# A decoder step on one core: scores of the expert search computed in blocks and kept in DRAM, their top-k placed beside the row gathers

## The chip, the cores and the metric

The kernel runs on 1 core of one Trainium2 chip. The metric is device microseconds of one execution. Before the change three runs gave 4662.03, 4676.72 and 4678.57 us; the median is 4676.72 us.

## The reference

One decoder layer on a prompt of 1024 tokens (D_MODEL 1024) and a sample group of 8 tokens. A mixer (gated linear attention and mLSTM, four heads each, merged by gates) is followed by the expert retrieval, PEER, and a last norm. All is float32. The part that matters here:

```python
h = _rmsnorm(x, norm1_g);  mix, states... = _mixer(h, ...)        # 4 heads, chunked recurrences over the tokens
x = x + mix
hb = _rmsnorm(x, norm2_g)
q = (hb @ wq).reshape(tokens, 8, 2, 128)                          # 8 search heads, two halves
s = einsum('thcd,ckd->thck', q, subkeys)                          # scores: 2 x 128 for each token and head
sv, si = top_k(s, 16)
cand = sv[:, :, 0, :, None] + sv[:, :, 1, None, :]                # 16 x 16 sums
top_v, top_pos = top_k(cand, 16);  eidx = cidx at top_pos         # 16 of 16384 experts for each head
g = softmax(top_v)
a = gelu(einsum('td,thkd->thk', hb, u_tab[eidx]))                 # 128 rows of u for each token
x = x + einsum('thk,thkd->td', g * a, v_tab[eidx])                # 128 rows of v for each token
y = _rmsnorm(x, final_g)
```

Each token needs 128 rows of u and 128 rows of v, 4 KB each.

## The kernel before

The work is cut into 8 chunks (tiles) of 128 tokens and a ninth tile of the 8 sample tokens (`CHUNKS`, `TILES`). There are three stages. `norm1_and_gates` makes the normed input and the gates. `mixer` runs the mixer for chunks 0 to `C0` - 1 (C0 = 4), head by head, and writes the state of each head to DRAM (`S_d`, `C_d`, `tail_d`). `merged` does all the rest: the mixer for chunks 4 to 7, the search, and the gathers of expert rows.

In `merged` every engine walks one list, `order`, written by `merged_schedule` (L1505), and acts on those items that it has a part in. An engine executes strictly in this order, so an item that waits holds up whatever stands behind it on that engine; other engines go on. SP issues its transfers in the order of the list too.

The backbone of the list are slots (`rows_items`, L1458). A slot gathers one u block and one v block with indirect DMAs from GpSimd (POOL, L1964): 128 rows of 4 KB, 512 KB, with one table row for each partition. For u, VectorE (DVE) multiplies the block by the tile's normed tokens and sums (L2509), one number a token. For v, TensorE (PE) multiplies it by weights laid out in `Z` and accumulates (L2134). The u blocks go through a ring of 4 buffers (`RU`), the v blocks through a ring of 7 (`RV`). A tile has 128 slots (`SLOTS`). Slots 0 to 127 hold u of tile 0 only, slots 128 to 1023 hold v of tile i and u of tile i + 1, slots 1024 to 1151 hold v of tile 7 only. u runs 4 slots ahead (`V_LAG`).

The other work is spread over the slots by `spans` in `merged_schedule`: each span is a list of items, a first and a last slot, and the items are spread over these by the costs in `COST`:

- *begin* of a tile (`begin_items`): load x and the mixer's output mT (`tile_in`, L1795), output projection with w_out on PE (`out`, L2006), residual and norm on DVE (`norm2`), store (`x2_out`).
- *search* of a tile (`search_items`, L1382), for each of 8 heads: `q` (8 matmuls with wq, L2031), `qT` (L2040), `sc` (scores into one PSUM bank, L2047), then on DVE `best` (top 16 of each half, read from PSUM, L2307), `sums`, `pick` (L2341, the indices that GpSimd waits for). `sc` of a head waits until DVE has read the scores of the head before (`scores_used`).
- *mixer* (`mixer_items`, L1409): 16 steps (4 heads x 4 chunks), projections on PE (L2070, weights `w_in` by L1878), and chains between PE, ACT and DVE. Its buffers and those of the search share the memory `extra`; w_out and wq share `weights` with the mixer's weights. So the search's weights are loaded again for tile 4 (`search_in`).

Tile 0 is searched before slot 0, with three u gathers behind each head. Tiles 1 to 3 are searched in slots 64 to 200, the mixer stands in slots 200 to 448, tile 4 in 448 to 556, tile 5 in 558 to 630, tiles 6 to 8 in 640 to 758, 768 to 886, 896 to 1014.

## Time and profile before

| | |
|---|---|
| median of three runs | 4676.72 us (4662.03 to 4678.57) |
| span of the profiled execution, first to last instruction | 4669.4 us |
| PE busy | 3344.0 us, 72% |
| DVE busy | 2698.1 us, 58% |
| POOL busy | 2287.1 us, 49% |
| ACT busy | 683.3 us, 15% |
| moved by DMA | 1285.70 MB, mean 275 GB/s |

The profile is that of one execution; its span is the time between its first and last instruction, and what a run needs around it is not in it. A share of the span is an average over stages that have different limits: `norm1_and_gates` and `mixer` last until 1117 us, the gathers begin at 1168 us.

### The profile page before, as it was taken

How to read it: one execution, taken by the hardware profiler on the slowest of the kernel's cores; microseconds unless marked ns; L12 is line 12 of the kernel's file. 1: busy time of each engine (PE TensorE's matmuls, PEld its weight loads, DVE VectorE, ACT ScalarE, POOL GpSimd, SP SyncE). 2: the span in 40 equal slices, each digit the busy share in tenths (PEclk: the TensorE clock that was granted, in tenths of full speed). 3: DMA queues.
4: the chain of work that ended last, by engine and by line, in shares of the span. 5: the costliest groups of instructions: out<-in, count | busy, mean ns of one | idle time of the engine just before them, and what ended most of it. 6: DMA issues, size and time to landing. Idle time of an engine off the chain costs nothing.

```text
span 4669.4 us, 37738 instructions
## 1 busy us (share of the span) xinstructions
PE 3344.0 (72%) x11487; PEld 1429.7 (31%) x11487; DVE 2698.1 (58%) x7500; ACT 683.3 (15%) x1389; POOL 2287.1 (49%) x2122
## 2 busy tenths in 40 slices
PE   5698989896405664988798946666576676676677
PEld 4354535354203431444344422222121121111111
DVE  4435444443869884566566645778567567656600
ACT  2122222121000000333333310000000000000000
POOL 0000000000363474566565646777677677777764
PEclk7799999897657886999998978888788788878799
DMA  4214141414485699899999889999999999999998
GB/s 156 59 40 130 40 130 41 129 41 155 160 272 189 256 347 308 311 372 320 357 329 370 307 295 407 374 378 375 337 402 384 349 403 393 372 373 375 362 329 287
DMA packets 454273, 1285.70 MB, mean 275 GB/s; under 512 B 77136, under 2 KB 160648, under 8 KB 452040
## 3 DMA queue, kind: packets, MB, share of 16 engines
q0 software_dynamic: 308768, 1129.45, 65.6%
q1 hardware_dynamic: 145320, 154.07, 10.2%
q8 instruction: 80, 1.31, 0.1%
q14 instruction: 105, 0.86, 0.1%
HBM read 1244.15 MB, written 39.20 MB: 275 GB/s over the span
## 4 chain that ended last, share of the span: by engine, by line
DMA 18%; POOL 17%; PE 15%; DVE 14%; issue 8%; SPq 3%; ACT 0%; DVEq 0%; POOLq 0%; ACTq 0%
DMA c_vb<-in_peer_v,c_idxT 11%; POOL c_ub L1964 9%; POOL c_vb L1964 8%; PE c_pj L2070 6%; DMA c_ub<-in_peer_u,c_idx 5%; PE c_acc L2134 5%; DVE c_ub L2509 4%; SPq L1878 1%; DMA out_p_n<-c_extra 1%; SPq L1856 1%; DMA c_extra<-in_ml_norm_g 1%; PE c_pj L2006 1%; PE c_pW L2031 1%; DVE c_extra L2355 1%; DVE c_extra L2351 1%
## 5 line engine op out<-in xcount | busy, mean ns | idle before, releaser
L2509 DVE CUSTOM_DVE_ANT_0 c_ub<-c_ub,c_h 128x1024 f32<-128x1024 f32 x1024 | 1240.0, 1224 | 826.3 <-DMA c_ub<-in_peer_u,c_idx 820.6
L2134 PE MATMUL c_acc<-c_vb,c_Z 128*32 128x512 f32 x4096 | 1185.3, 746 | 590.2 <-DMA c_vb<-in_peer_v,c_idxT 586.3
L1964 POOL DMA_INDIRECT c_ub<-in_peer_u,c_idx x1024 | 1115.2, 1089 | 716.9 <-DVE c_a L2509 398.6
L1964 POOL DMA_INDIRECT c_vb<-in_peer_v,c_idxT x1024 | 1114.6, 1088 | 566.8 <-PE c_acc L2134 300.5
L2134 PEld LDWEIGHTS c_acc<-c_vb,c_Z 128*32 128x32 f32 x4096 | 192.6, 121 | 1471.0 <-DMA c_vb<-in_peer_v,c_idxT 1135.6
L2070 PE MATMUL c_pj<-weights,c_extra 128*128 128x512 f32 (+1 forms) x1280 | 533.7, 572 | 58.0 <-DMA weights<-in_w_in 33.6
L834 PE MATMUL b_pj<-weights,b_hcB 128*128 128x512 f32 (+1 forms) x1280 | 526.2, 568 | 1.1 <-ACT b_s_v L1073 1.1
L489 POOL DMA_DIRECT2D weights<-in_w_in x40 | 36.5, 923 | 670.0 <-PE b_pj L834 655.9
L2070 PEld LDWEIGHTS c_pj<-weights,c_extra 128*128 128x128 f32 x1280 | 249.2, 199 | 332.0 <-issue 324.5
L834 PEld LDWEIGHTS b_pj<-weights,b_hcB 128*128 128x128 f32 x1280 | 248.2, 196 | 254.7 <-issue 247.5
L2031 PE MATMUL c_pW<-weights,c_extra 128*128 128x256 f32 (+1 forms) x720 | 193.8, 423 | 6.8 <-ACT c_extra L2172 6.8
L2047 PE MATMUL c_pZ<-c_subT,c_extra 128*128 128x128 f32 (+1 forms) x288 | 67.4, 374 | 146.2 <-DVE c_extra L2319 146.2
L2006 PE MATMUL c_pj<-weights,c_extra 128*128 128x512 f32 x256 | 129.6, 662 | 50.8 <-issue 38.2
L900 PE MATMUL b_pj<-weights,hTs 128*8 128x512 f32 (+1 forms) x320 | 143.3, 613 | 30.6 <-DVE b_s_gateA L1246 19.2
L2183 ACT ACTIVATE c_extra<-c_pY 128x256 f32<-128x256 f32 (+1 forms) x72 | 26.1, 362 | 902.1 <-PE c_pY L2040 902.1
L2031 PEld LDWEIGHTS c_pW<-weights,c_extra 128*128 128x128 f32 (+1 forms) x720 | 139.8, 203 | 46.8 <-issue 22.8
L2018 PE MATMUL c_pj<-ident,c_extra 128*128 128x128 f32 (+1 forms) x144 | 29.1, 378 | 131.3 <-DVE c_extra L2304 131.3
L2047 PEld LDWEIGHTS c_pZ<-c_subT,c_extra 128*128 128x128 f32 (+1 forms) x288 | 51.4, 243 | 205.2 <-issue 204.1
L2031 PE MATMUL c_pW<-c_extra 128*128 128x256 f32 (+1 forms) x432 | 105.4, 380 | 0.0
L686 POOL DMA_DIRECT2D weights<-in_w_out x1 | 0.9, 882 | 205.3 <-PE b_pj L834 205.3
L2006 PEld LDWEIGHTS c_pj<-weights,c_extra 128*128 128x128 f32 x256 | 53.3, 215 | 123.1 <-issue 123.1
L2509 DVE DVE_READ_ACCUMULATOR2_ANT c_a<- 128x1 f32 x1024 | 83.7, 82 | 0.0
(435 smaller groups left out, 3430.6 us busy)
## 6 DMA issues: line engine op xcount, KB each, us to landing
weights<-in_w_in POOLq DMA_DIRECT2D x32, 1024.0 KB, 8.0
weights<-in_w_in SPq DMA_DIRECT2D x32, 1024.0 KB, 22.5
c_ub<-in_peer_u,c_idx POOLq DMA_INDIRECT x1024, 6.3
c_vb<-in_peer_v,c_idxT POOLq DMA_INDIRECT x1024, 6.3
b_hcB<-hT_d SPq DMA_DIRECT2D x16, 512.0 KB, 5.4
b_s_C<-in_state_mlstm_c SPq DMA_DIRECT2D x8, 1024.0 KB, 12.7
out_s_c<-b_s_C SPq DMA_DIRECT2D x8, 1024.0 KB
c_extra<-hT_d SPq DMA_DIRECT2D x16, 512.0 KB, 7.1
```

The costliest lines, as they stand in the source:

```text
L834: last = nc.tensor.matmul(pj[g % 2][:, 0:WIDTH[g]], hc[:, b, k, :], w[g][:, k, :], start=(k == 0), stop=(k == KT - 1))
L900: last = nc.tensor.matmul(pj[g % 2][0:NS, 0:WIDTH[g]], res["hTs"][:, k, :], w[g][:, k, :], start=(k == 0), stop=(k == KT - 1))
L1856: sp.dma_start(taps[:, a_, k, 0:CONV], io["conv_w"][:, lo:lo + P].rearrange("j p -> p j"))\
L1878: sp.dma_start(w[group][:, :, at:at + width], io["w_in"].rearrange("(k p) n -> p k n", p=P) [:, :, first + h * width:first + (h + 1) * wid ...
L1964: nc.gpsimd.indirect_dma_start(out=out, out_offset=None, in_=io[table], in_offset=bass.IndirectOffsetOnAxis(ap=at, axis=0)).then_inc(loade ...
L2006: last = nc.tensor.matmul(pj[half][0:rows, :], src, wout[:, kt, half * 512:(half + 1) * 512], start=(kt == 0), stop=(kt == KT - 1))
L2031: last = nc.tensor.matmul(pW[0:rows, 0:2 * DK], hT[:, kt, 0:rows], from_wq[:, k * 2 * DK:(k + 1) * 2 * DK], start=(kt == 0), stop=(kt == K ...
L2047: last = nc.tensor.matmul(pZ[0:rows, c * NK:(c + 1) * NK], qT[:, c, 0:rows], subT[:, c, :], start=True, stop=True)
L2070: last = nc.tensor.matmul(pj[g_ % 2][:, 0:WIDTH[g_]], hc[:, b, kt, :], w[g_][:, kt, :], start=(kt == 0), stop=(kt == KT - 1))
L2134: last = nc.tensor.matmul(acc[half][j * SUB:(j + 1) * SUB, :], Z[:, lo:lo + SUB], vb[:, turn % RV, half * 512:(half + 1) * 512], start=(s ...
L2351: last = nc.vector.tensor_tensor(hot[0:rows, c], bc(pi[0:rows, c, :], 2, TOPK), bc(iota[0:rows, :], 1, TOPK), ALU.is_equal)
L2509: nc.vector.tensor_tensor_reduce(ub[:, turn % RU, :], ub[:, turn % RU, :], h2[:, b, :], 1.0, 0.0, ALU.mult, ALU.add, a[:, b, k:k + 1]).the ...
```

## The change

`C0` stays 4, so `CUTS` is (4, 8). The mixer is written for any number of cuts (a *visit* is one head in one part; states would be stored and loaded between visits before the last part), and with these cuts it has the same 16 steps as before.

- The search is split. *Score* items (`score_items`) compute q, qT and sc of a tile; ACT copies the scores of each head from PSUM to SBUF, and SP stores two heads at a time (256 KB) to `scores_d` in DRAM. *Top-k* items (`best_items`) load them again, two heads at a time into two buffers, and do best, sums, pick, softmax and idxT. `sc` waits for ACT's copy and no longer for DVE.
- Placement: scores of tile 0 before slot 0, with the top-k of its first head and four u gathers behind its fourth head; the rest of its top-k in slots 0 to 100; scores of tiles 1 to 3 in slots 0 to 102; mixer in slots 102 to 450; begin and scores of tile 4 in 450 to 494; tiles 5 to 8 at 494, 584, 674 and 764, 90 slots each; top-k of tile n from 24 slots (tile 4: 34) ahead of its first u slot to 90 slots behind that; the sample's top-k in slots 988 to 1044. Items are spread by the cost of the slots (2.8, 1.9 or 1.4) and not by their number.
- The pauses of the mixer's start are 3 of cost 10 (were 2 of 30), that of tile 4 is gone (was 30).
- w_in of the first two groups is loaded once the output projection of the last tile before the mixer is done, the other groups once its q is done; w_out and wq come back during the last mixer step.
- The convolution's taps stay in SBUF from `mixer` on (`taps_all`); `merged` loads them no more.
- idxT goes through the PSUM bank `pk` (was `pY`). `RING`, the number of tiles whose indices are kept, is 3 (was 5).

The diff, cut to its core:

```diff
-C1 = CHUNKS - C0
-STEPS = HEADS * C1
+CUTS = (C0, CHUNKS)
+VISITS = [(h, lo, hi) for lo, hi in zip(CUTS, CUTS[1:]) for h in range(HEADS)]
...
-RING = 5
+RING = 3
...
-        "num": 1.3, "squares2": 1.0, "cst": 1.3, "mix": 4.5, "s4": 0.8, "mT": 0.5, "pause": 30.0}
+        "num": 1.3, "squares2": 1.0, "cst": 1.3, "mix": 4.5, "s4": 0.8, "mT": 0.5, "pause": 10.0}
...
+def score_items(tiles, behind=()):
+    order = []
+    for n in tiles:
+        ending = begin_items(n + 1) if n + 1 in tiles else list(behind)
+        order += [("hT", n, 0)]
+        for t in range(PH + 2):
+            if t >= 2:
+                order += [("sc", n, t - 2)]
+                if t % 2:
+                    order += [("scores_out", n, (t - 2) // 2)]
+            if 1 <= t < PH + 1:
+                order += [("qT", n, t - 1)]
+            if t < PH:
+                order += [("q", n, t)]
...
+def best_items(n):
+    order = [("scores_in", n, 0), ("scores_in", n, 1)]
+    for hd in range(PH):
+        order += [("best", n, hd), ("sums", n, hd)]
+        if hd % 2 and hd // 2 + 2 < PAIRS:
+            order += [("scores_in", n, hd // 2 + 2)]
+        order += [("pick", n, hd)]
+    order += [("softmax", n, 0)]
...
+    early = best_items(0)
+    lead = early.index(("pick", 0, 0)) + 1
+    first = score_items([0], begin_items(1) + (weights_ahead(0) if C0 == 2 else []))
+    at = first.index(("scores_out", 0, 1)) + 1
+    order = first_items(0) + first[:at] + early[:lead] + [("u", 0, k) for k in range(V_LAG)] + first[at:]
...
-    spans = [(with_rows_in(chain(range(1, C0)), 1), SLOTS - 64, 2 * SLOTS - 56),
-             (mixer_items(), 2 * SLOTS - 56, C0 * SLOTS - 64),
-             (with_rows_in(prepare_items(C0), C0), C0 * SLOTS - 64, C0 * SLOTS + 44)]
...
+    spans = [(early[lead:], 0, 100)]
+    at = 34 * (C0 - 1)
+    spans.append((score_tiles(range(1, C0), 0), 0, at))
+    for p in range(1, len(CUTS)):
+        n = CUTS[p - 1]
+        spans.append((mixer_items(p - 1), at, U_AT[n] - 62))
+        spans.append((first_items(p) + score_items([n], begin_items(n + 1)
...
+                      U_AT[n] - 62, U_AT[n] - 18))
...
+    for n in range(1, CHUNKS):
+        spans.append((best_items(n), U_AT[n] - (34 if n in CUTS else 24), U_AT[n] + 90))
+    at = U_AT[CUTS[-2]] - 18
+    for n in phase_tiles(len(CUTS) - 1)[1:]:
+        begin = [] if n == CUTS[-2] + 1 else begin_items(n)
+        spans.append((begin + score_items([n]), at, at + 90))
+        at += 90
+    spans.append((best_items(CHUNKS), U_AT[-1] + SLOTS - 36, V_AT[-1] + 20))
...
+            def scores_out(n, pair, rows):
+                sp.wait_ge(scores_copied, n * PH + 2 * pair + 2)
+                sp.dma_start(res["scores_d"][n, pair, 0:rows],
+                             scored[0:rows, pair % 2].rearrange("p j k -> p (j k)"))\
+                    .then_inc(scores_stored[pair % 2], 16)
+
+            def scores_in(n, pair, rows):
+                turn = n * PAIRS + pair
+                sp.wait_ge(scores_stored[turn % 2], 16 * (turn // 2) + 16)
+                if turn >= 2:
+                    sp.wait_ge(scores_used, 2 * (turn - 1))
+                sp.dma_start(scores[0:rows, turn % 2].rearrange("p j c k -> p (j c k)"), res["scores_d"][n, pair, 0:rows])\
+                    .then_inc(scores_loaded[turn % 2], 16)
...
-                        sp.dma_start(taps[:, a_, k, 0:CONV], io["conv_w"][:, lo:lo + P].rearrange("j p -> p j"))\
-                            .then_inc(taps_loaded, 16)
...
-                    after(pe, scores_used, hh)
+                    after(pe, scores_copied, hh)
...
+                elif what == "sc":
+                    act.wait_ge(scores_done, hh + 1)
+                    turn = n * PAIRS + k // 2
+                    if k % 2 == 0 and turn >= 2:
+                        act.wait_ge(scores_stored[turn % 2], 16 * (turn // 2))
+                    nc.scalar.activation(scored[0:rows, turn % 2, k % 2, :], pZ[0:rows, 0:2 * NK], ACT.Copy)\
+                        .then_inc(scores_copied, 1)
```

## Rows read from the trace of the kernel before

**Rows 1.** Stretches: from:to and us, then busy (instructions) by engine; PEclk, DMA share, GB/s.

```profile
1168.00:1262.00 94.00, 32.10 (x115) 25.91 (x114) 84.18 (x297) 4.15 (x11) 27.47 (x25) 0.67 0.42 140
1262.00:1392.00 130.00, 14.39 (x30) 5.91 (x28) 85.19 (x141) 0.00 (x0) 84.76 (x69) 0.55 0.81 271
1392.00:1512.00 120.00, 67.16 (x240) 49.78 (x240) 109.00 (x353) 7.23 (x18) 43.84 (x40) 0.76 0.61 201
1512.00:1782.00 270.00, 165.84 (x724) 98.06 (x723) 232.07 (x755) 18.60 (x47) 158.43 (x146) 0.81 0.81 296
...
1900.00:2700.00 800.00, 701.85 (x2651) 339.70 (x2650) 505.77 (x1352) 296.59 (x503) 497.88 (x431) 0.93 0.95 339
...
2860.00:4410.00 1550.00, 1042.64 (x3360) 306.97 (x3360) 1032.98 (x2652) 56.68 (x157) 1161.05 (x1086) 0.80 0.99 377
4410.00:4669.00 259.00, 182.26 (x571) 31.16 (x571) 27.61 (x70) 6.06 (x23) 141.78 (x146) 0.92 0.88 310
```

**Rows 2.** Stretches of line 2509 alone, DVE's dot products: DVE busy (records), PEclk, DMA.

```profile
1168.00:1262.00 94.00, 26.00 (x45) 0.67 0.42 140
1262.00:1392.00 130.00, 83.58 (x138) 0.55 0.81 271
1392.00:1512.00 120.00, 45.57 (x76) 0.76 0.61 201
1512.00:1782.00 270.00, 88.19 (x146) 0.81 0.81 296
...
1900.00:2700.00 800.00, 262.20 (x430) 0.93 0.95 339
...
2860.00:4410.00 1550.00, 662.95 (x1089) 0.80 0.99 377
```

**Rows 3.** DMA issues: tiles, issuing queue, count, KB each, median us to landing.

```profile
c_ub<-in_peer_u,c_idx POOLq DMA_INDIRECT x1024, 6.3
...
c_extra<-mixT_d SPq DMA_DIRECT2D x8, 512.0 KB, 10.5
...
C_d<-b_C SPq DMA_DIRECT2D x4, 257.0 KB, 3.0
c_extra<-C_d SPq DMA_DIRECT2D x4, 257.0 KB, 7.7
```

**Rows 4.** Instructions in order of time, 1117 to 1170 us: start, us, what.

```profile
1122.14 15.54 PE L2006 MATMUL c_pj<-weights,c_extra 128*128 128x512 f32 x32 [12.62 <-DMA c_extra<-mixT_d]
...
1160.31 2.32 PE L2031 MATMUL c_pW<-weights,c_extra 128*128 128x256 f32 x10
...
1164.95 2.32 PE L2031 MATMUL c_pW<-weights,c_extra 128*128 128x256 f32 x10
...
1159.77 0.50 DVE L2315 MAX8 c_sv<-c_pZ 128x8 f32<-128x128 f32 x2 [15.52 <-PE c_pZ L2047]
...
1168.77 1.01 POOL L1964 DMA_INDIRECT c_ub<-in_peer_u,c_idx  x1 [50.61 <-DVE c_idx L2359]
```

**Rows 5.** DMA queues of the page: packets, MB, share of 16 engines' span.

```profile
q0 software_dynamic: 308768, 1129.45, 65.6%
q1 hardware_dynamic: 145320, 154.07, 10.2%
```

**Rows 6.** Stretch of line 2134 alone, v matmuls (four records a slot): PE, PEld busy.

```profile
1900.00:2700.00 800.00, 114.09 (x864) 24.35 (x864) 0.93 0.95 339
```

**Rows 7.** Waits, 2860 to 4400 us: waiting engine and line, cause, us, times, longest.

```profile
POOL c_ub L1964 <- issue: 156.7, 514, 0.3
```

**Rows 8.** SP's queue in order of time at the mixer's start: start, us of issuing.

```profile
1799.04 32.40 SPq L1856 DMA_DIRECT2D c_extra<-in_conv_w  x8
...
1836.32 29.23 SPq L1878 DMA_DIRECT2D weights<-in_w_in  x10
```

**Rows 9.** The chain that ended last, in order of time, at a head's change: start, us.

```profile
2109.65 17.84 DMA out_p_n<-c_extra
```

**Rows 10.** PE in order of time at the start of tile 6: start, us, what, idle before.

```profile
3350.07 9.15 PE L2006 MATMUL c_pj<-weights,c_extra 128*128 128x512 f32 x16 [19.17 <-issue]
```

More of the change, by code:

```diff
@@ L1499, in rows_items, with put @@
-    return slots
-EARLY = 3 * (PH - 1)
+    slots = [[] for _ in range(V_AT[-1] + SLOTS)]
+    def put(at, *items):
+        slots[at] += items
+    for i in range(CHUNKS):
+        put(V_AT[i] + 20, ("xr_in", i, 0))
+        for part in range(2, 8):
+            put(V_AT[i] + 16 * part - 10, ("fill", i, part))
+    last = V_AT[-1]
+    put(last + 24, ("spread", CHUNKS, 0), ("xr_in", CHUNKS, 0))
+    for h in range(PH):
+        put(last + 40 + 4 * h, ("us", CHUNKS, h))
+        put(last + 84 + 4 * h, ("vs", CHUNKS, h))
@@ L1505, in merged_schedule, with slot_cost @@
+    return slots
+def slot_cost(slot):
+    kinds = {what for what, n, k in slot}
+    return 2.8 if {"u", "v"} <= kinds else 1.9 if "u" in kinds else 1.4
 def merged_schedule():
[L1507 to L1514 removed]
@@ L1515, in merged_schedule @@
-    slots = rows_items()
-    def chain(tiles):
-        items = begin_items(tiles[0]) if tiles else []
+    slots = rows_items()
+    begun = [sum(slot_cost(s) for s in slots[:at]) for at in range(len(slots) + 1)]
+    early = best_items(0)
[3 more added lines that the diff above has]
+    order = first_items(0) + first[:at] + early[:lead] + [("u", 0, k) for k in range(V_LAG)] + first[at:]
```

430 lines of the change are left out of this document (259 added, 171 removed).

## The prediction, on record before the changed kernel ran

> **What bounds the kernel now.** I read the stretches of the span first, for all engines [rows 1], then the dot products' own counts in the same stretches [rows 2], then landing times of transfers [rows 3], the start in order of time [rows 4] and the DMA queues [rows 5]. A "slot" is one place of the schedule that gathers one u row block and one v row block. The counts of line 2509 (two records for each dot product) turn time into slots.
>
> The first 1117 us (norm, first mixer half) are not touched. After that, bytes decide: the span 2860 to 4410 has a DMA share of 0.99, with PE at 1042.64 and DVE at 1032.98 of 1550 us [rows 1]; 1089 records are 544.5 dot products, so a slot takes 2.85 us. Before 1782 it is different. From 1262 to 1392 only dot products run: 69 in 130 us, 1.88 us each, DVE 64% busy, DMA 0.81: the ring of four buffers goes round, the landing being 6.3 us [rows 3]. From 1392 to 1782 DVE is 87% busy (109.00 + 232.07 of 390) with DMA at 0.61 and 0.81. There DVE bounds, with the top-k of tiles 1 to 3 squeezed beside 111 dot products. From 1900 to 2700, the second mixer half, DMA has 0.95 and PE 701.85 of 800 us: both are near their end. Idle DMA in the seven rows is 0.58 x 94 + 0.19 x 130 + 0.39 x 120 + 0.19 x 270 + 0.05 x 800 + 0.01 x 1550 + 0.12 x 259, some 264 us. No schedule can give back more than that.
>
> **What the change does not do.** C0 stays 4 and CHUNKS 8, so CUTS is (4, 8): the mixer was already in two parts and no state is carried over another cut. The loops under "if C0 > 2" are the old ones, and RING 3 makes no wait (the third tile back is gathered long before). These edits are costed at nothing. What changes is where the work stands: scores of tiles 1 to 3 in slots 0 to 102 (were with their top-k in 64 to 200), mixer in slots 102 to 450 (were 200 to 448), each tile's top-k from 24 slots ahead of its first u slot over 114 slots.
>
> **Stretch A, to slot 128 (dot product 132).** Before, the first gather goes out at 1168.77 [rows 4] and dot product 132 falls at about 1519 (45 + 138 + 76 records by 1512). After, the first gather waits for four heads' scores, not one: the first scores are at DVE at 1159.77, and heads follow each other on PE every 4.64 us (rows at 1160.31 and 1164.95) [rows 4], so the fourth is there 14 us later. The block then goes to DRAM and back: 256 KB, for which the nearest row is the 257 KB store of 3.0 us, and loads of that size under traffic 7.7 [rows 3]; I take 3 + 4, bounds 4 and 16 for the two. With 9.0 us for the first top-k (1159.77 to 1168.77) the first gather starts at 1168.77 + 21 = 1190. Four dot products later DVE stands at the norm of tile 1, which in the new order is ahead of all others, behind four more heads (18 us), mT's load and 32 output matmuls (15.54 us [rows 4]). I put the start of slot 0 at 1216.
>
> In 128 slots DVE then has 128 x 1.20 = 154 us of dot products (45.57 us for 38 [rows 2]); a head of top-k costs (109.00 - 45.57 + 232.07 - 88.19) / 24 = 8.6 us with its share of norms, of which seven of tile 0 and 1.7 of tile 1 fall here, 75 us; the mixer's share of 26 slots is 26 x 0.81 = 21 us (below). That is 250 us, and 241 by the ring alone (128 x 1.88). Both together won't reach either; the before rows ran DVE at 0.86 to 0.91 where it was the bound. I take 0.80, 2.4 us a slot and 10 us for the mixer's first weights: 1216 + 307 + 10 = 1533, bounds 1216 + 241 = 1457 and 1216 + 2.7 x 128 = 1562. So A ends 14 us later than before: v starts no earlier, but by then the scores of tiles 1 to 3 are done and the mixer has begun.
>
> **Stretch B, slots 128 to 450.** Before, this was 1519 to 2743 (the running count of line 2509 reaches 132 and 452 there) for 320 slots, 3.83 us each. DMA work a slot in the mixer rows: 800 x 0.95 / 215 = 3.53 us. A slot without mixer costs 1550 x 0.99 / 544.5 = 2.82. The difference, 0.71 x 248 slots = 176 us, now lies over 348 slots: 0.51. With the reload of scores, 1.05 MB a tile at 3.09 us/MB (10.2% of 4669.4 us for 154.07 MB [rows 5]) or 0.02 a slot, that is 3.35. Head changes of the mixer stall as before, so I keep a share near 0.95: 3.5 us a slot, 322 x 3.5 = 1127.
> Do the engines hold this? DVE: 1.22 + 0.60 (8.6 x 8 / 114) + mixer (505.77 - 262.20) / 215 x 248 / 348 = 0.81, together 2.6 of 3.5, 75%. PE: (701.85 - 114.09) / 215 x 248 / 348 = 1.95 at the granted clock of 0.93, plus 0.53 for v (114.09 / 216 [rows 6]). The clock is 0.80 where PE is 67% busy; then 1.95 becomes 2.27 and PE is at 80%. GpSimd: a gather takes 1.15 us (497.88 / 431) and 0.30 between two (156.7 / 514 [rows 7]), 2.9 a slot. All below 3.5, none far. Bounds: 3.3 (DMA never idle, 1063) and 3.85 (the pace of before, 1240).
> The 18 loads of the convolution's taps go: SP took 32.40 us to issue the second eight of them, from 1799.04, and the first weights only followed at 1836.32 [rows 8]. Two groups of weights are now loaded ahead as well. This saving is part of what takes 3.83 to 3.5.
>
> **Stretch C, slots 450 to 1024.** Before 2750 (count 454) to 4410, 1660 us at 0.99. What is added is on the full resource: scores out and in, some 8 MB for tiles 4 to 7, 8 x 3.09 = 25 us. Taken as free it would be 0, at the mean of a queue 25; with DMA at 0.99 I take 25. The copies of scores hide on ACT, busy for 56.68 of 1550 us. PE no longer waits with scores for DVE; it gains nothing where DMA ends last. The start of tile 4 has no pause now: out(4) stands on PE in slot 450, behind the stores of the last state (17.84 us for p_n in an earlier head [rows 9]), and x2 and mT (10.5 us [rows 3]), so PE holds back v for some 30 us; the ring of seven v buffers covers about 24. With w_out and wq loaded ahead I put 3 us for it: 1688. Bounds: 1640 and 1740.
> By the Trainium skill (DMA: Bandwidth & Descriptors, "Issuing engines are not separate DMA queues") transfers issued by SP run on the same 16 DMA engines as GpSimd's gathers and interleave with them; the two queues' shares, 65.6 and 10.2% [rows 5], agree with that. By its fit of bytes / 436 GB/s plus 2 us a transfer the 8 MB would be an estimated 18 us of data, not 25.
>
> **Stretch D** (last v tile and the sample): 259 us before, at a latency of one v ring; the sample's top-k moves to slots 988 to 1044, and DVE, 27.61 of 259 us busy there, has room. Unchanged.
>
> **Sum.** 1533 + 1127 + 1688 + 259 = 4607 us of span, against 4669.4. The median of the runs, 4676.7, lies 7 us above that span, and I add them: 4614 us, 1.3% faster.
>
> **Rivals.**
> 1. *DMA full from slot 128 on.* Fewer stalls as each engine's load is even: 3.3 us a slot, A at 1490, C at 1665: 1490 + 1063 + 1665 + 259 + 7 = 4484. For: 0.99 in C with engines two thirds busy. Against: three head changes in which PE waits for a store and a load. Chance 0.17.
> 2. *A wash.* The new start and the missing pause at tile 4 eat the gain: A at 2.6 us a slot, 1559, and 30 us of gathers lost at slot 450: 4614 + 26 + 27 = 4667. For: SP issues nothing ahead of its queue, so mT always lands late (PE idle 19.17 us before L2006 at 3350 [rows 10]). Chance 0.15.
> 3. *DVE in order becomes the bound of B: slower.* Top-k pieces and mixer chains stand in one queue, each waits for ACT or PE, and behind it stand dot products whose ring has only four buffers; GpSimd, in order, then holds v too. The pace of before, 3.85, stays though the mixer is thinner: 1533 + 1240 + 1688 + 259 + 7 = 4727. It decides from 3.70 us a slot. For: from 1512 to 1782 DVE at 86% gave 3.7 us a slot at a DMA share of 0.81. Against: DVE's load is 2.6, not 3.1. Chance 0.15.
> 4. *GpSimd becomes the bound of C.* A gather takes 0.97 us in D, where DVE is still (141.78 / 146), 1.07 in C and 1.23 beside dot products alone (84.76 / 69). If all of C came to 1.23, a slot would be 2 x 1.53 = 3.06, C 1756: 4682. The Trainium skill (GPSIMD Engine Reference, "Key points") says that GpSimd shares its SBUF interfaces with VectorE and contends with its instructions of two SBUF inputs. DVE has no more of them in C than before. Chance 0.05.
>
> **How the numbers follow.** The forecast has 0.48. A measurement here can't tell 0.5% (23 us) from nothing. Faster by more: 0.45 of the forecast's and 0.17 and 0.02 of rivals 1 and 2, 0.64; within: 0.17; slower: 0.19. The range of 4500 to 4725 cuts half of rival 1 and half of rival 3, 0.2 in all.
>
> **What would show it.** Right: first gather near 1190; DMA share 0.95 or more and 3.4 to 3.6 us a slot from slot 128 to the mixer's end near 2660; C longer by 20 to 30 us at share 0.99. Wrong: a slot of 3.7 or more in B with DVE waiting for ACT or PE; A ending after 1560; a hole of gathers over 30 us at the first output matmul of tile 4.

## The result, and the profile after

The median of the changed kernel is 4517.23 us (4 runs, 4509.39 to 4526.75), of the kernel before on the same chip 4675.33 us (4 runs, 4662.03 to 4678.57). The ratio is 0.9667 with a 95% interval of 0.9642 to 0.9691: 3.3% faster, 158 us. The forecast was 4614 us. Its sign and its range (4500 to 4725) hold, its size does not: 62 us were forecast. The profiled execution has a span of 4524.8 us against 4669.4, 145 us less; that difference is what the traces can explain.

First the changed kernel by its own stages, as [rows 1] show it for before. The cuts are the prediction's slots 128, 450, 560 and 1023, found by running busy time of the dot products' line (1.218 us each); they lie within three dot products of the slot. Columns: from:to and us, then busy time (instructions) of PE, PEld, DVE, ACT, POOL, then PEclk, DMA share, GB/s.

```profile
1168.00:1542.00 374.00, 240.78 (x972) 172.94 (x972) 257.22 (x661) 47.74 (x116) 167.75 (x140) 0.83 0.75 258
1542.00:2648.00 1106.00, 864.98 (x3158) 378.12 (x3154) 830.34 (x2413) 315.56 (x550) 720.18 (x644) 0.88 0.97 359
2648.00:2983.00 335.00, 235.62 (x865) 95.65 (x866) 200.13 (x500) 21.50 (x58) 225.68 (x214) 0.84 0.97 370
2983.00:4267.00 1284.00, 852.84 (x2633) 220.32 (x2631) 858.17 (x2176) 50.54 (x140) 956.70 (x924) 0.81 1.00 389
4267.00:4525.00 258.00, 182.39 (x567) 30.90 (x561) 43.16 (x141) 8.93 (x26) 141.01 (x145) 0.91 0.87 306
```

The kernel before, cut at the same slots; these edges differ from those that the prediction used.

```profile
1168.00:1560.00 392.00, 141.15 (x508) 105.14 (x507) 309.82 (x894) 17.72 (x44) 161.50 (x137) 0.67 0.59 194
1560.00:2770.00 1210.00, 940.26 (x3595) 456.69 (x3594) 784.18 (x2196) 339.09 (x591) 736.87 (x651) 0.88 0.93 331
2770.00:3097.00 327.00, 207.49 (x672) 65.37 (x670) 204.41 (x528) 12.36 (x32) 220.80 (x210) 0.79 1.00 389
3097.00:4414.00 1317.00, 883.84 (x2813) 251.56 (x2812) 860.03 (x2174) 44.83 (x127) 987.43 (x925) 0.80 0.98 377
4414.00:4669.00 255.00, 179.18 (x562) 30.42 (x559) 25.30 (x66) 5.75 (x22) 139.43 (x145) 0.93 0.88 309
```

Row against row: A is 18 us shorter, B 104, the first part of C (to slot 560) 8 longer, the rest of it 33 shorter, D 2 longer. Rows cut by slots are good to a few us only. By the starts of the same dot products (132, 454, 564 and the last) in both traces A is 20 us shorter, B 98, the first part of C 4 longer and the rest 31 shorter. Slot 450 now comes at 2648, not at 2770: 123 us of the 145 are won by there. The two rows from slot 560 deserve a second look: nearly the same DVE work, GpSimd and PE busy 31 us less each (PE with 180 instructions fewer), and 389 GB/s where there were 377, although the DMA share was already 0.98.

Stretch A of the kernel before held one long gap. GpSimd's waits from 1380 to 1560 (engine, line, cause, us, times, longest):

```profile
POOL c_ub L1964 <- DVE c_a L2509: 116.7, 28, 44.7
```

The longest, 44.7 us, runs from 1509 to 1553.7. DVE worked at top-k, a norm and a softmax in that time and waited 12.7 us for scores from PE; no dot product started between 1504.5 and 1552.1. In the changed kernel the longest such wait ahead of slot 128 is 24.7 us, at 1462.

The page's DMA queues, which answer to [rows 5]:

```profile
q0 software_dynamic: 308768, 1129.45, 66.3%
q1 hardware_dynamic: 144136, 170.95, 11.3%
```

The gathers' 1129.45 MB are the same. Their share of 16 engines' time was 65.6% of 4669.4 = 3063 us and is 66.3% of 4524.8 = 3000 us. The same bytes took less time on the DMA engines, so a share is not a count of bytes.

The start in order of time, for [rows 4]: start, us, engine, line, what, and in brackets the idle time before and its cause.

```profile
1194.67 1.01 POOL L2149 DMA_INDIRECT c_ub<-in_peer_u,c_idx  x1 [73.96 <-DVE c_idx L2555]
...
1218.29 3.79 PE L2206 MATMUL c_pj<-ident,c_extra 128*128 128x128 f32 x16 [6.58 <-DVE c_extra L2499]
...
1224.51 1.99 POOL L2149 DMA_INDIRECT c_ub<-in_peer_u,c_idx  x1 [0.30 <-issue]
1226.80 0.94 POOL L2149 DMA_INDIRECT c_ub<-in_peer_u,c_idx  x1 [0.30 <-issue]
```

The first gather starts at 1194.67 (forecast 1190), and the next tile's normed rows reach PE at 1218.29 (slot 0 was put at 1216). The last two lines show one gather of 1.99 us and one of 0.94: GpSimd's time for the same instruction is not a constant, which will matter below.

The issuing queue of SP, as in [rows 8]: start, us of issuing, line, what.

```profile
1173.22 9.60 SPq L1955 DMA_DIRECT2D scores_d<-c_extra  x2
1182.87 2.01 SPq L1964 DMA_DIRECT2D c_scores<-scores_d  x2
...
1449.68 19.50 SPq L2040 DMA_DIRECT2D weights<-in_w_in  x3
1476.79 1.05 SPq L1964 DMA_DIRECT2D c_scores<-scores_d  x2
```

The taps' loads are gone, and three loads of the mixer's weights take SP 19.50 us. Behind them and ten small loads stands a load of scores, and DVE pays for that place in the queue. The waits from 1459 to 1542 (engine, line, cause, us, times, longest):

```profile
DVE c_sv L2511 <- DMA c_scores<-scores_d: 21.0, 1, 21.0
```

At the start of tile 4 the hole that the prediction named is there. The waits from 2648 to 2983:

```profile
POOL c_vb L2149 <- PE c_acc L2322: 28.7, 10, 23.8
PE c_pj L2194 <- issue: 23.8, 1, 23.8
```

PE stands 23.8 us in front of out(4), and GpSimd, with all v buffers given out, stands as long. Even so slots 450 to 560 take only 4 to 8 us more than before, since GpSimd's waits for DVE's u buffers, 42.7 us there before, went down.

### The profile page after: what moved, and what is told of

The parts are those of the page before. It is cut to its first block, busy times and chain, and to the rows that moved or that the text cites. A ratio compares the mean times of both kernels' runs of the same rounds, so it can differ in the third digit from the quotient of the medians.

```text
span 4524.8 us, 37950 instructions
## 1 busy us (share of the span) xinstructions
PE 3362.8 (74%) x11487; PEld 1412.8 (31%) x11487; DVE 2695.1 (60%) x7500; ACT 706.4 (16%) x1459; POOL 2252.7 (50%) x2122
## 3 DMA queue, kind: packets, MB, share of 16 engines
q0 software_dynamic: 308768, 1129.45, 66.3%
## 4 chain that ended last, share of the span: by engine, by line
DMA 21%; POOL 20%; PE 11%; issue 9%; DVE 9%; SPq 4%; ACT 1%; DVEq 0%; ACTq 0%; POOLq 0%
DMA c_vb<-in_peer_v,c_idxT 11%; POOL c_vb L2149 10%; POOL c_ub L2149 10%; DMA c_ub<-in_peer_u,c_idx 9%; PE c_acc L2322 5%; SPq L2040 3%; DVE c_ub L2705 3%; PE c_pj L2258 3%; PE c_pj L2194 1%; PE c_pW L2219 1%; DVE c_extra L2738 0%; SPq L2021 0%; DMA c_extra<-in_ml_norm_g 0%; DMA c_scores<-scores_d 0%; SPq L2086 0%
## 5 line engine op out<-in xcount | busy, mean ns | idle before, releaser
L2322 PE MATMUL c_acc<-c_vb,c_Z 128*32 128x512 f32 x4096 | 1235.4, 748 | 623.5 <-DMA c_vb<-in_peer_v,c_idxT 615.0
L2149 POOL DMA_INDIRECT c_ub<-in_peer_u,c_idx x1024 | 1094.3, 1069 | 710.6 <-DVE c_a L2705 369.2
L2149 POOL DMA_INDIRECT c_vb<-in_peer_v,c_idxT x1024 | 1100.6, 1075 | 460.4 <-issue 272.4
L2219 PE MATMUL c_pW<-weights,c_extra 128*128 128x256 f32 (+1 forms) x720 | 180.3, 401 | 7.4 <-ACT c_extra L2360 7.4
L2219 PEld LDWEIGHTS c_pW<-weights,c_extra 128*128 128x128 f32 (+1 forms) x720 | 129.5, 188 | 45.2 <-issue 24.6
L2452 ACT ACTIVATE c_Z<-c_pk 128x16 f32<-128x16 f32 x64 | 11.1, 188 | 515.5 <-PE c_acc L2322 513.2
L2378 ACT ACTIVATE c_extra<-c_pZ 128x256 f32<-128x256 f32 (+1 forms) x72 | 27.5, 382 | 384.3 <-PE c_pZ L2234 382.6
L2511 DVE MAX8 c_sv<-c_scores 128x8 f32<-128x128 f32 (+1 forms) x144 | 34.6, 281 | 82.9 <-DMA c_scores<-scores_d 82.9
```

The source lines that it names most:

```text
L2149: nc.gpsimd.indirect_dma_start(out=out, out_offset=None, in_=io[table], in_offset=bass.IndirectOffsetOnAxis(ap=at, axis=0)).then_inc(loade ...
L2219: last = nc.tensor.matmul(pW[0:rows, 0:2 * DK], hT[:, kt, 0:rows], from_wq[:, k * 2 * DK:(k + 1) * 2 * DK], start=(kt == 0), stop=(kt == K ...
L2322: last = nc.tensor.matmul(acc[half][j * SUB:(j + 1) * SUB, :], Z[:, lo:lo + SUB], vb[:, turn % RV, half * 512:(half + 1) * 512], start=(s ...
L2378: nc.scalar.activation(scored[0:rows, turn % 2, k % 2, :], pZ[0:rows, 0:2 * NK], ACT.Copy)\
L2511: last = nc.vector.max(out=v[:, 0:8], in_=s)
```

## The experiments

All are edits of the changed kernel unless the text says otherwise. The table has what each left: the time of slots 450 and 1023 by the count of dot products, the profiled span, and the ratio to the kernel before on the same chip.

| run | slot 450 | slot 1023 | span | ratio (95%) |
|---|---|---|---|---|
| before | 2770.6 | 4414.2 | 4669.4 | 1 |
| changed | 2647.8 | 4267.4 | 4524.8 | 0.9667 (0.9642 to 0.9691) |
| changed, again (after_again) | 2658.0 | 4267.5 | 4524.8 | 0.9704 (0.9674 to 0.9733) |
| mixer_200 | 2688.7 | 4314.8 | 4570.2 | 0.9741 (0.9711 to 0.9770) |
| mixer_140 | 2678.4 | 4287.4 | 4544.1 | 0.9756 (0.9727 to 0.9784) |
| topk_early | 2697.4 | 4307.5 | 4561.8 | 0.9799 (0.9762 to 0.9835) |
| topk_all_early | 2709.6 | 4335.1 | 4590.4 | 0.9798 (0.9777 to 0.9818) |
| taps_again | 2667.4 | 4280.8 | 4537.8 | 0.9718 (0.9695 to 0.9741) |
| loads_late | 2648.2 | 4284.8 | 4537.1 | 0.9699 (0.9676 to 0.9722) |
| taps_loads | 2669.2 | 4304.9 | 4557.4 | 0.9740 (0.9708 to 0.9772) |
| all_back | 2737.1 | 4390.1 | 4646.7 | 0.9914 (0.9884 to 0.9944) |
| decoupled (on before) | 2764.4 | 4406.1 | 4664.3 | 1.0014 (0.9997 to 1.0031) |
| scores_late | 2644.9 | 4267.5 | 4523.8 | 0.9694 (0.9659 to 0.9728) |
| twice_scores | 2665.4 | 4298.7 | 4552.7 | 0.9758 (0.9727 to 0.9788) |
| start | 2657.4 | 4281.5 | 4538.9 | 0.9680 (0.9645 to 0.9715) |
| half_dot | 2573.4 | 4147.5 | 4401.9 | one run |
| half_rows | 2400.4 | 3942.3 | 4149.7 | one run |
| ring_5_6 | 2654.9 | 4331.2 | 4644.3 | 0.9929 (0.9906 to 0.9952) |
| ring_4_8 | 2648.4 | 4264.8 | 4487.8 | 0.9586 (0.9556 to 0.9617) |

The two rows of the changed kernel show how far two measurements of one thing lie apart: 0.0037 (17 us), and 10 us at slot 450. A difference below that is not told from nothing, and the cost of an edit is given below as a range, against both.

### What sets the pace of the last tiles: half_dot and half_rows

```diff
 # half_dot
-nc.vector.tensor_tensor_reduce(ub[:, turn % RU, :], ub[:, turn % RU, :], h2[:, b, :], ...
+nc.vector.tensor_tensor_reduce(ub[:, turn % RU, 0:512], ub[:, turn % RU, 0:512], h2[:, b, 0:512], ...
 # half_rows: the same, and
-nc.gpsimd.indirect_dma_start(out=out, ..., in_=io[table],
+nc.gpsimd.indirect_dma_start(out=out[:, 0:512], ..., in_=io[table].rearrange("n (a d) -> (n a) d", a=2),
-    vb[:, turn % RV, half * 512:(half + 1) * 512],
+    vb[:, turn % RV, 0:512],
```

> The changed kernel with u's dot products over 512 of the 1024 columns (the other half is left out of the sum); gathers as they are. It halves DVE's instruction (1.22 us) and the time in which it holds two SBUF inputs, and moves the same bytes. Theory 'bytes' (the prediction's): from slot 450 the slot stays at 2.85 us, since DMA's share is 0.99 there; only the start and the mixer stretch gain some 20 us, 4500 us in all. Rival 'issue': in that stretch GpSimd is never idle (a gather 1.03 us plus 0.30 between two, twice a slot 2.67), and the part of a gather above 0.94 us comes from DVE; then a gather falls to about 0.97, the slot to 2.55 to 2.6, and the kernel to 4300 to 4380 us.

> As half_dot, and every gather moves 2 KB a row instead of 4 KB (half of each row of u and v is left out; matmuls read the same half twice, so PE's work is the same). Against half_dot it changes bytes alone. Theory 'bytes': the slot falls from 2.85 us to what GpSimd can issue, 2 x 1.25 = 2.5 us or less, well below half_dot. Rival 'issue': no faster than half_dot by more than 1 or 2 per cent, the slot at 2.5 to 2.6 in both, at a DMA share near 0.5.

Measured: spans of 4401.9 and 4149.7 us, one run each. From slot 560 to 1023 a slot takes 2.77 us in the changed kernel, 2.70 in half_dot and 2.66 in half_rows (by the starts of the same dot products). Both theories on record missed half_dot: 'bytes' had 2.85 and 4500 us, 'issue' 2.55 to 2.6 and at most 4380. half_rows is 1.3% faster a slot than half_dot, within the 1 or 2% that 'issue' allowed. The stretches (columns as above), half_dot first:

```profile
2902.00:4147.00 1245.00, 837.61 (x2627) 219.99 (x2628) 616.43 (x2174) 50.63 (x140) 886.87 (x920) 0.81 1.01 400
```

Then half_rows:

```profile
2721.00:3942.00 1221.00, 824.79 (x2597) 214.05 (x2597) 612.78 (x2160) 50.38 (x139) 934.32 (x915) 0.81 0.71 209
```

Half the bytes bring the DMA share to 0.71, and against half_dot a slot gets only 0.03 us shorter. If bytes alone had set the pace, half_rows would have run far faster. What sets it is seen in GpSimd's waits in the same stretches. The kernel before first, 3097 to 4414, buffer waits alone:

```profile
POOL c_vb L1964 <- PE c_acc L2134: 47.5, 56, 12.4
POOL c_ub L1964 <- DVE c_a L2509: 22.9, 18, 3.1
```

The changed kernel, 2983 to 4267:

```profile
POOL c_ub L2149 <- issue: 134.8, 442, 0.3
POOL c_vb L2149 <- issue: 125.2, 410, 0.4
POOL c_ub L2149 <- DVE c_a L2705: 33.0, 19, 4.5
POOL c_vb L2149 <- PE c_acc L2322: 32.7, 53, 10.5
```

half_dot, 2902 to 4147:

```profile
POOL c_ub L2149 <- issue: 122.3, 400, 0.6
POOL c_vb L2149 <- issue: 119.7, 388, 1.6
POOL c_vb L2149 <- PE c_acc L2322: 68.9, 67, 13.2
POOL c_ub L2149 <- DVE c_a L2705: 43.0, 58, 4.0
```

half_rows, 2721 to 3942:

```profile
POOL c_vb L2149 <- issue: 128.2, 421, 0.3
POOL c_ub L2149 <- issue: 118.8, 390, 0.3
POOL c_ub L2149 <- DVE c_a L2705: 21.3, 66, 1.5
POOL c_vb L2149 <- PE c_acc L2322: 18.4, 38, 5.5
```

Add for the changed kernel: 956.70 busy + 134.8 + 125.2 between two gathers + 33.0 + 32.7 waiting for a buffer = 1282.4 of 1284 us. GpSimd waits for a buffer in only 5% of the stretch; for the rest it is issuing. Before it was the same: 987.43 busy, 259.4 between gathers and 70.4 of buffer waits are 1317.2 of 1317 us. In half_dot a gather takes 886.87 / 920 = 0.964 us instead of 956.70 / 924 = 1.035, and now it waits 112 us for buffers at a DMA share of 1.01. From issue to landing it takes 8.1 us there in the median, against 6.6 in the changed kernel and 3.7 in half_rows: in half_dot the transfers queue. So two limits lie close together: issuing, 2 x (1.035 + 0.305) = 2.68 us a slot, and the transfers, 2.70 us a slot at 400 GB/s in half_dot. Lifting one only reaches the other.

This holds for the last tiles and not for the mixer's stretch. Of the 252 us between half_dot and half_rows only some 33 lie between slots 450 and 1023. Slots 128 to 450 take 1066 us in half_dot, at a DMA share of 1.00, and 925 in half_rows, at 0.80: there bytes do count.

By the Trainium skill (GPSIMD Engine Reference, "Key points") GpSimd shares its SBUF interfaces with VectorE and contends with its instructions of two SBUF inputs. half_dot agrees: with the dot product at half width, a gather is 0.07 us shorter. half_rows does not: its dot products are as short, and a gather takes 934.32 / 915 = 1.021 us. In both, and in the changed kernel, half of all gathers take 0.95 us or less; the mean is made by the long ones. Over 1.2 us are 18% before, 14% in the changed kernel, 3% in half_dot and 15% in half_rows. What makes a gather long is open.

### Are the added bytes paid for: twice_scores

```diff
+def copies(n, pair):
+    for c in range(2):
+        sp.dma_start(res["scores_x"][n, pair, c], io["x_prompt"][... P rows, c * 512:(c + 1) * 512]).then_inc(copied, 16)
 # called behind each scores_out; waited for only at the end
```

It adds transfers only: 72 copies of 256 KB, 18.9 MB, with nobody waiting for them.

> The changed kernel with the traffic of the scores added once more: behind each store of two heads SP issues two copies of 256 KB from DRAM to DRAM, which nothing waits for until the end (18.9 MB read and written). Theory 'bytes' (the prediction's 3.09 us/MB on the full resource): 30 to 50 us more, 4547 to 4567 us. Rival 'issue': DMA has room beside GpSimd's pace, and the copies cost less than 10 us.

Measured: the span grows by 28 us, and the ratio by 0.0054 or 0.0091 against the two measurements of the changed kernel, 25 to 42 us. That is 1.3 to 2.2 us per MB; the prediction took 3.09. The rival, under 10 us, falls. So the stores and loads of scores are not free, and by an estimate from this run their some 8 MB in stretch C cost 10 to 18 us. C still ended shorter than before, so something else gave back more.

### The mixer's density: mixer_200 and mixer_140

```diff
-    at = 34 * (C0 - 1)
+    at = 200        # mixer_140: at = 140
```

The mixer's slots become 200 to 450, as dense as before, and the rest stays.

> The changed kernel with one number changed: scores of tiles 1 to 3 spread over slots 0 to 200 and the mixer over 200 to 450, as dense as before, instead of 0 to 102 and 102 to 450. Theory 'placement' (the prediction's stretch B): the thinner mixer is what gave the 100 us of stretch B; this loses 70 to 100 us of it, 4590 to 4620 us. Rival 'coupling': the gain came from PE no longer waiting for DVE's top-k, from top-k spread evenly and from weights loaded ahead, which all stay; then 4520 to 4550 us.

> The changed kernel with scores of tiles 1 to 3 over slots 0 to 140 and the mixer over 140 to 450. mixer_200 reached slot 128 at 1504 us of its span against 1542, and lost 79 us in the stretch behind. By these two ends: slot 128 near 1510, then 322 slots at 3.50 us or 1127, and 1877 for the rest: 4514 us of span, 10 us under the changed kernel or equal. If the hole at slots 106 to 132 of the changed kernel moves with the mixer's start, 4530 us or more.

Measured: mixer_200 is at slot 450 41 us later than the changed kernel and its span is 45 us longer; by the ratios it is 17 to 35 us. The median, 4561.17 us, lies between the two theories on record (4590 to 4620 and 4520 to 4550 us). It is 38 us ahead at slot 128 (1503.8, with no mixer work there yet) and loses 79 in B. What B loses stands in one line of GpSimd's waits. The kernel before, 1560 to 2770:

```profile
POOL c_vb L1964 <- PE c_acc L2134: 180.8, 54, 32.1
POOL c_ub L1964 <- DVE c_a L2509: 126.2, 51, 9.1
POOL c_ub L1964 <- issue: 83.5, 274, 0.3
POOL c_vb L1964 <- issue: 83.0, 272, 0.3
```

The changed kernel, 1542 to 2648:

```profile
POOL c_ub L2149 <- DVE c_a L2705: 159.3, 58, 25.3
POOL c_vb L2149 <- issue: 87.7, 287, 0.5
POOL c_ub L2149 <- issue: 80.5, 264, 0.3
POOL c_vb L2149 <- PE c_acc L2322: 58.7, 35, 13.7
```

mixer_200, 1504 to 2689:

```profile
POOL c_ub L2149 <- DVE c_a L2705: 165.4, 70, 13.8
POOL c_vb L2149 <- PE c_acc L2322: 156.2, 60, 15.2
```

With its busy time GpSimd's account closes in B too: 736.87 + 180.8 + 126.2 + 166.5 = 1210.4 of 1210 before, 720.18 + 58.7 + 159.3 + 168.2 = 1106.4 of 1106 after. The difference of 104 us is -122.1 (v buffers that PE hands back late), +33.1 (u buffers that DVE hands back late), -16.7 (gathers: seven fewer between the cuts, and shorter ones) and +1.7. The line with PE is the one that follows the mixer's density. It is 156 to 188 us in each of the six traces with a mixer of 250 slots (before, mixer_200 and four runs below), and 53 to 71 in the nine with full work and seven v buffers where it is spread over 310 to 348. So the density is shown as the main cause of B's gain, 79 of 104 us. It is not worth that much to the kernel, since 38 of them come back out of stretch A. mixer_140 has 71.4 us there, but 199.1 us of waits for u buffers. It was expected at a span of 4514 and took 4544.1, 19 us more than after_again on the same chip.

### The top-k just in time: topk_early and topk_all_early

```diff
-    at = 34 * (C0 - 1)
+    at = 200
-    spans.append((best_items(n), U_AT[n] - ..., U_AT[n] + 90))
+    lo, hi = {1: (64, 109), 2: (109, 155), 3: (155, 200)}.get(n, (U_AT[n] - ..., U_AT[n] + 90))
+    # topk_all_early: 4: (482, 556), 5: (566, 630), further n: (128 * n - 108, 128 * n - 10)
```

Both have mixer_200 in them, and RING 4.

> mixer_200 with the top-k of tiles 1 to 3 also back in slots 64 to 200, where the kernel before had it (scores of tiles 1 to 3 in 0 to 132, rest of tile 0's top-k in 0 to 64, RING 4, since more tiles are ready ahead). From tile 4 on it is the changed kernel. Theory 'top-k in time': the top-k moved out of the stretch where DVE was 87% busy is the larger part of the gain; this gives 4600 to 4640 us, 40 to 80 us over mixer_200. Rival: mixer_200 already lost what placement gives, and this stays within 15 us of it, 4550 to 4580 us.

> As topk_early, and the top-k of tiles 4 to 8 in the slots of the kernel before too (482 to 556, 566 to 630, then 98 slots a tile up to 10 ahead of its u; the sample's in 916 to 1014). If the denser top-k made stretch C of the kernel before 24 us longer, this is 15 to 30 us over topk_early; if not, within 8 us of it.

Measured: topk_early against mixer_200 is 8 us shorter by the span and 10 us longer by the median (4571.62 against 4561.17). Its own share is not told from nothing. The theory on record, that top-k in time is the larger part of the gain, falls. GpSimd waits longer for v buffers than in mixer_200 (180.1 us for 156.2) and less for u buffers (85.5 for 165.4). topk_early, 1543 to 2697:

```profile
POOL c_vb L2150 <- PE c_acc L2323: 180.1, 55, 19.8
POOL c_ub L2150 <- DVE c_a L2706: 85.5, 54, 7.6
```

For tiles 4 to 8, topk_all_early against topk_early is a small difference in one place: slots 560 to 1023 take 1294 us, not 1281, with gathers of 973.62 / 923 = 1.055 us, not 956.70 / 924 = 1.035. In the medians (4577 and 4572) it is lost. In all ten traces with the changed kernel's order there these slots take 1280 to 1291 us, with gathers of 1.033 to 1.048. The two with the early top-k (this one and all_back below) take 1294 and 1298, with 1.055 and 1.062. So the early top-k goes with longer gathers, by little more than the scatter.

### The taps and the loads ahead: taps_again, loads_late, taps_loads, all_back

```diff
 # taps_again: 18 loads of the taps at the mixer's start, ACT waits for them
+sp.dma_start(taps[:, a_, k, 0:CONV], io["conv_w"][:, lo:lo + P].rearrange("j p -> p j")).then_inc(taps_loaded, 16)
 # loads_late: no weights ahead of the mixer's start, w_out and wq only at tile 4's start
-    return [("w_in", p * HEADS, g) for g in range(2)]
+    return []
-    order += [("w_in", v0, g) for g in range(2, NG)] + [("chunk_in", first + 1, 0)]
+    order += [("w_in", v0, g) for g in range(NG)] + [("chunk_in", first + 1, 0)]
 # taps_loads: both.  all_back: both and topk_all_early
```

> The changed kernel with the 18 loads of the convolution's taps at the mixer's start again. SP took 43 us for them before, ahead of the first weights; now two groups of weights are already there. Expected: 5 to 25 us more, 4522 to 4542 us; if SP's time is hidden behind the pauses, under 5 us.

> The changed kernel with no weights loaded ahead: w_in of all groups at the mixer's start (with 6 pauses, as before's 60 of cost), w_out and wq behind the mixer's last store. Theory 'placement': the holes at the mixer's start and at tile 4 come back, 15 to 40 us more, 4532 to 4557 us. Rival: gathers fill the time, as the bytes are the same, under 8 us.

> The changed kernel with the taps loaded again and all weights loaded late, together. Theory 'one queue': SP first spends some 40 us on the taps' issues, then on w_in, so that the mixer's first projection waits for both in turn; 45 to 80 us over the changed kernel, 4570 to 4605 us. Rival 'additive': the sum of the two single runs, 25 to 40 us, 4550 to 4565 us.

> topk_all_early with taps and loads as in taps_loads: scores still go to DRAM and PE does not wait for DVE, but every item stands where the kernel before had it. If placement, taps and loads are all there is, 4650 to 4690 us (the ratio within 0.5% of 1); if something else gave gains, 4600 to 4640 us.

Measured: taps_again and loads_late add 13 and 12 us to the span, and both ratios lie inside the interval of after_again. taps_again is at slot 128 12 us later; loads_late loses 22 us in one place, slots 450 to 560 (357 us, not 335, the hole at tile 4), of which part comes back behind it. Together they add 33 us (17 to 34 by the ratios), near the sum of the two, as the rival had it; 'one queue', 45 to 80 us, did not come. In their trace SP's queue stands as in [rows 8], two blocks in a row (taps_loads):

```profile
1440.65 7.52 SPq L2019 DMA_DIRECT2D c_taps<-in_conv_w  x8
1451.19 9.46 SPq L2019 DMA_DIRECT2D c_taps<-in_conv_w  x8
1464.21 23.75 SPq L2048 DMA_DIRECT2D weights<-in_w_in  x10
```

all_back puts the mixer, the top-k of tiles 1 to 8, the taps and the loads back, and the kernel stays 0.9% faster than before, 23 us by the span. Not every item stands where the kernel before had it, though its expectation says so: the scores keep their place (tiles 1 to 3 in slots 0 to 132, tiles 5 to 8 from 494 on), the first gather still comes at 1195, items are spread by cost, and tile 4 has no pause. Its wait for v buffers is back (1551 to 2737):

```profile
POOL c_vb L2158 <- PE c_acc L2331: 174.6, 57, 18.0
```

So the edits undone here account for some 122 us of the 145 (98 to 115 us by the ratios). The taps and the loads together cost 33 us on the changed kernel and 56 on topk_all_early (spans), so the shares do not simply add up. The rest, 20 to 40 us, is given to no edit. The traces show where it lies: all_back is 33 us ahead of the kernel before at slot 450, gives 28 back up to slot 560, where GpSimd stands 49.4 us at the start of tile 4, and gains 19 behind it. Ahead of slot 450 no wait of GpSimd for a buffer is longer than 18 us, where the kernel before has three, of 44.7, 32.1 and 24.3.

### PE's wait for DVE in the scores: decoupled

On the kernel before: ACT copies each head's scores out of PSUM, PE waits for that copy and not for DVE's top-k.

```diff
+elif what == "sc":
+    act.wait_ge(scores_done, hh + 1)
+    nc.scalar.activation(scored[0:rows, k % 2, :], pZ[0:rows, 0:2 * NK], ACT.Copy).then_inc(scores_copied, 1)
-                    after(pe, scores_used, hh)
+                    after(pe, scores_copied, hh)
```

> The kernel before with one part alone: ACT copies each head's scores from PSUM to SBUF (two heads in turn), PE's next scores wait for that copy and no longer for DVE, and DVE reads its top-k from SBUF. Nothing goes to DRAM and no item moves. Theory 'coupling': PE's waits for DVE in scores (146 us over the kernel) held v back, and gathers took 1.07 us beside them; the kernel gains 15 to 40 us, 4640 to 4660 us, with the gather in the last tiles down to 1.04. Rival 'placement': no gain without moving the items, 4670 to 4680 us.

Measured: 1.0014 (0.9997 to 1.0031), nothing. In the order of the kernel before, PE's wait for DVE's top-k was off the path; the theory that the block of scores wins by freeing PE falls. The wait for v buffers did not move either (1562 to 2764; 180.8 before):

```profile
POOL c_vb L1966 <- PE c_acc L2136: 176.0, 47, 32.7
```

### Where PE computes the scores: scores_late

```diff
-        spans.append((begin + score_items([n]), at, at + 90))
+        lo = 558 if n == 5 else 128 * (n - 1)
+        spans.append((begin + score_items([n]), lo, lo + (72 if n == 5 else 90 if n == CHUNKS else 118)))
```

> The changed kernel with begin and scores of tiles 5 to 8 moved to the slots where the kernel before had their search (558, 640, 768, 896); top-k stays. If stretch C gained 24 us because the scores left the last tiles, this loses it: 4530 to 4540 us, with the gather at 1.06 us. If the gain came from the decoupling of PE and DVE it stays at 4512 to 4522 us.

Measured: the time moves some 10 us between tiles (slots 560 to 644 take 7 us less, slots 900 to 1023 14 more, by the starts of the same dot products) and the end stays: slots 450 to 1023 1622.6 against 1619.6, 0.9694. What the place of the scoring inside C is worth is not told from nothing.

### The start: start

```diff
-    order = first_items(0) + first[:at] + early[:lead] + [("u", 0, k) for k in range(V_LAG)] + first[at:]
+    order = first_items(0) + first[:cut] + early[:1] + first[cut:at] + early[1:lead] + [...] + first[at:]
```

The first load of scores stands right behind the first store.

> The changed kernel with the first load of scores behind the first store (two heads) and not behind the second. The first gather goes out at 1194.67 now; it moves 8 to 12 us ahead, but DVE then waits for tile 1's norm all the same, so the kernel gains 0 to 8 us: 4510 to 4520 us.

Measured: the first dot product ends at 1189.9 us instead of 1200.9, and the end does not follow (4538.9 by the span, 0.9680). The time won is spent again at once: behind the first four gathers GpSimd waits 29.0 us for DVE, not 15.1.

### The rings: ring_5_6 and ring_4_8

```diff
 # ring_5_6
-RU = 4
-RV = 7
+RU = 5
+RV = 6
 # ring_4_8: the scores' buffer holds one head a turn, not two, which makes room for
-RV = 7
+RV = 8
-        scores = sb("scores", [P, 2, 2, 2, NK])
+        scores = sb("scores", [P, 2, 2, NK])
```

> The changed kernel with 5 buffers for u and 6 for v (were 4 and 7). The dot products of the first stretch come every 2.4 us where DVE alone would allow 2.0. If the u ring bounds them, slot 128 comes 15 to 30 us sooner; v's ring of 6 may cost in the last 128 slots (250 us at the latency of the ring, up to 15%, 35 us). Expected 4490 to 4560 us.

> The changed kernel with 8 buffers for v (was 7) and 4 for u; the room comes from loading scores one head at a time instead of two (the same bytes in twice as many loads). If v's ring sets the pace: two full groups of four are then in flight, stretch D falls by 30 to 50 us and stretch C by up to 40, 4440 to 4480 us. If GpSimd's issuing and DMA together set it, stretch C stays within 10 us and only D gains: 4480 to 4500 us.

Measured: ring_5_6 is at slot 450 7 us behind the changed kernel, then 57 us longer in C and 56 in D, which puts it outside the expected range. Its stretches C and D:

```profile
2655.00:4331.00 1676.00, 1126.69 (x3498) 318.91 (x3499) 1056.01 (x2662) 72.16 (x198) 1232.88 (x1135) 0.79 0.98 371
4331.00:4644.00 313.00, 196.33 (x562) 34.90 (x559) 42.67 (x141) 8.94 (x26) 142.18 (x146) 0.83 0.75 252
```

ring_4_8 goes the other way, in D alone:

```profile
4265.00:4488.00 223.00, 169.13 (x557) 29.38 (x557) 40.30 (x127) 8.63 (x25) 136.10 (x142) 0.95 0.94 349
```

The last stretch, where v alone is gathered, takes 313, 257 and 223 us with 6, 7 and 8 v buffers. PE takes v in fours, so with six only two are in flight while four are used. In A, B and C the eighth buffer gives nothing that is told from noise (3 us in C), as the expectation had it for the case that GpSimd's issuing and DMA set the pace there. ring_4_8 has a median of 4489.44 us (4487.90 to 4491.93) against 4688.65 on the same chip, ratio 0.9586 (0.9556 to 0.9617). It is the fastest full version of this study, some 28 to 38 us below the changed kernel's two medians (4517.23 and 4527.49), and 38 to 55 us by the ratios.

## Why the prediction had the sign right and the size wrong

The step that failed is stretch C. The prediction took it as bound by bytes and added 25 us for the bytes of the scores, where GpSimd's issuing of gathers set the pace and the stretch became 24 us shorter. With it went the counting of the kernel before in stretch A, which missed a gap of 44.7 us that the new order shortened.

The forecast span was 4607 us, the measured one 4524.8. By its own terms: A ended at 1541.6 (forecast 1533), B took 1106 (1127), C 1620 (1688), D 257 (259): +9 - 21 - 68 - 2 = -82. The median lies 8 us below the profiled span here and not 7 above, which makes 97 of it. Set as gains against before at the true edges:

| stretch | forecast | measured |
|---|---|---|
| A | +14 | -18 |
| B | -104 | -105 |
| C | +28 | -24 |
| D | 0 | +2 |

**The kernel before at slots 128 and 450: a gap missed.** The prediction halved the records of line 2509 stretch by stretch [rows 2] and had 129.5 dot products by 1512; the trace has 128, so the counting is off by little. From there it went on at the pace of the rows to dot product 132 at about 1519. But no dot product started between 1504.5 and 1552.1, and GpSimd stood for 44.7 us of it. Slot 128 of before was at 1559.5. Slot 450 was at 2770.6 (its dot product 454 started at 2764.2), not 2750. A therefore started from a wrong before, and C had 1644 us before, not 1660; 16 of the 68 us in C are from there.

**Stretch A: its end was right, its gain was not.** The first gather and slot 0 were forecast within 5 us each, the end within 9. Of 18 us gained over before, none was forecast, since the gap was not seen. The place of the scores' load on SP behind 19.50 us of weights was not seen either; it cost DVE 21.0 us, and GpSimd 24.7 us, where the prediction had put 10 us for the mixer's weights.

**Stretch B: right in size, by a derivation that saw half of it.** That the size came out is in part luck. 3.5 us a slot was forecast, 1106 / 322 = 3.43 measured; the DMA work in a slot is 0.97 x 3.43 = 3.33 (forecast 3.35). The engines' loads held. What the prediction called "head changes stall as before" is where it was too careful: the share went to 0.97. And the saving came as 122 us less of GpSimd waiting for PE's v buffers, which the DMA sum does not name. The mixer's density is shown as its main cause; the taps and the weights ahead are seen together only. That bytes count in this stretch is borne out by half_rows, with 925 us for 1066.

**Stretch C: the step that failed.** The prediction read a DMA share of 0.99 as "bytes decide" and put the scores' 25 us on top. The trace and half_rows show that GpSimd's issuing set the pace, 95% of the time before and after, and that the share is not a rate: 377 GB/s at 0.98 before, 389 at 1.00 after, 400 at 1.01 in half_dot. For the same reason the 264 us of idle shares that the prediction added up were no ceiling: the gathers' own DMA time fell by 63 us with the same bytes. The added bytes do cost, 1.3 to 2.2 us per MB by twice_scores instead of 3.09. But from slot 560 to 1023 gathers of 1.035 us instead of 987.43 / 925 = 1.067 gave back some 2 x 463 x 0.032 = 30 us. With the top-k of tiles 4 to 8 early it is 1.055 and 1.062 in two traces, against 1.033 to 1.048 in the ten with the top-k spread, and 1.059 (979.76 / 925) in decoupled, where all items stand as before. So part of the 0.032 may go with the place of the top-k. What makes the rest, and why a gather grows, is open.

**The hole at tile 4: its cost about right, its sizes not.** Forecast: some 30 us of v held back, 24 covered by the ring, 3 us lost. Measured: PE did no v matmul from 2635.8 to 2675.2 us, 39 us; the ring covered 16 of them and GpSimd stood for 23.8. That slots 450 to 560 took only 4 to 8 us more than before is in part luck, since other waits there went down. With the loads late it would have been 22 more.

**Stretch D: right**, 257 for 259, and that the number of v buffers sets it is shown by the ring runs.

**The rivals.** Rival 1 (4484) came nearer to 4517 than the forecast, but with none of its terms: A was at 1542 for its 1490, B at 3.43 for 3.3, C at 1620 for 1665. Rival 2's hole at tile 4 is real, its wash is not: A ended at 1542, not 1559. Rival 3, the pace of before in B through DVE in order, did not come; GpSimd's waits for DVE's u buffers did grow by 33 us, which is its mechanism at some 30% of its price (1240 - 1127 = 113 us). Rival 4 named the right engine for C and had the sign wrong: GpSimd is what paces C, but a gather became shorter, not longer. The rows of before had shown it: 1161.05 us of gathers in 1550 [rows 1] and 156.7 us of gaps ahead of the u gathers alone [rows 7]; with as much for v that is 95% of the stretch.

## What to carry to other kernels

Before a stretch is called bound by bytes, close the account of the engine that issues its transfers: if busy time, gaps between two issues and buffer waits add up to the stretch and the waits are a few per cent, issuing sets the pace whatever the DMA share says. Work that an engine does in order beside a ring of buffers can be cheaper thin and long than dense and short (here 348 slots instead of 250, worth 17 to 45 us in all, though 310 were worth no more than 250 by the ratio); the wait of the issuing engine for that ring (here 180.8 to 58.7 us) is the line to watch. Before a pace is carried on past the end of a row, look for a gap just behind it. At an end where only one ring is left, count the buffers beyond what the consumer takes at a time: one more v buffer was worth 34 us here.
